# Transposes of the MLP and gating activations moved from TensorE to VectorE 32x32 pieces

### What is the reference?

```python
def squared_relu_mlp(h, w_up, w_down):
    return jnp.square(jax.nn.relu(h @ w_up)) @ w_down

def sgu_mixer(h, w_in, ln_g, ln_b, w_s, b_s, w_out):
    z = jax.nn.gelu(h @ w_in)
    u, v = z[..., :SGU_WIDTH], z[..., SGU_WIDTH:]
    ...                                  # vn: v, layer-normed; sv: vn mixed over tokens by w_s, plus b_s
    gated = u * sv.reshape(B, S, SGU_WIDTH)
    return gated @ w_out

for i in range(DEPTH):
    ...
    h = h + rms_norm(a, g[1])            # a: the mixer of rms_norm(h, g[0])
    c = squared_relu_mlp(rms_norm(h, g[2]), mlp_w_up[i], mlp_w_down[i])
    h = h + rms_norm(c, g[3])
```

### What does the change do?

The TensorE transposes of `s` are gone. For each block, VectorE writes `sT`, 128 partitions by 4 steps by 256 tokens in SBUF, with 16 transposes: each takes 32 partitions of `s` and writes 32 partitions of `sT`, 8 squares of 32x32 in one instruction. Four of them fill one group of 32 partitions of `sT`; after each four VectorE makes one `w_lo` slab. ScalarE then copies all of `sT` to `b_hi` in one instruction, and VectorE takes the difference to `b_lo` in one, where there were two of each. The first block of the next product waits before each pair of slabs for that pair's quarter of `b_lo`. `sT` lies where the gating unit's `ln_b` row was, whose load now comes after the first layer's MLP.

```diff
+        sT = work[:, 0:4 * SEQ].rearrange("p (k n) -> p k n", k=4)
...
 # gpsimd
-            load_row(3, lnb, ln_b[0])
...
             load_row(2, gain[:, :], ln_g[0])
+            load_row(3, lnb, ln_b[0])
...
 # tensor
-            def transpose_s(t, use, ready, count):
-                pe.wait_ge(ready, count)
-                at_least(pe, t_lo, (use - 1) * 4)
-                for k in range(4):
-                    last = nc.tensor.transpose(tb[t][:, k * P:(k + 1) * P], s[:, t, k * P:(k + 1) * P], ident[:, :])
-                last.then_inc(t_filled, 1)
...
+            def first_down(blk, index):
+                for pair in range(PAIRS):
+                    pe.wait_ge(b_ready, index(pair + 1))
+                    for half in range(TOK):
+                        multiply(blk, b_hi, b_lo, pair, half)
...
                     with pe.Fori(1, NB) as j:
-                        plain_block(blk + j, a_hi, a_lo, both(q, j - 1))
-                    down(q, blk + NB, 0, both(q, NB - 1))
+                        plain_block(blk + j, a_hi, a_lo)
+                    first_down(blk + NB, lambda j: b_index(layer, q, j))
...
 # scalar
-            def split_s(t, use, kb0):
-                act.wait_ge(t_filled, use + 1)
-                nc.scalar.activation(b_hi[:, bass.ds(kb0, 4), t * P:(t + 1) * P],
-                                     tb[t][:, :].rearrange("p (k n) -> p k n", k=4), ACT.Copy).then_inc(t_hi, 1)
+            def turned_to_b(n, j):
+                act.wait_ge(s_turned, n + 1)
+                nc.scalar.activation(b_hi[:, bass.ds(j * 4, 4), :], sT, ACT.Copy).then_inc(b_hi_made, 1)
...
                         split_ahead(blk + j, 0)
-                        up_splits(q, j - 1)
-                        for pair in range(1, PAIRS):
-                            split_ahead(blk + j, pair)
+                        split_ahead(blk + j, 1)
+                        s_to_b(q, j - 1)
+                        split_ahead(blk + j, 2)
+                        split_ahead(blk + j, 3)
                         up_evac(blk + j)
...
 # vector
+            def turn_s(dst):
+                for src in range(4):
+                    part = s[src * 32:src * 32 + 32, :, :].rearrange("p t (k n) -> p k t n", n=P)
+                    turned = sT[dst * 32:dst * 32 + 32, :, :].rearrange("p k (t n) -> p k t n", n=P)
+                    last = nc.vector.transpose(turned[:, :, :, src * 32:src * 32 + 32],
+                                               part[:, :, :, dst * 32:dst * 32 + 32])
+                return last
+
+            def turn_to_b(n, j, blk):
+                dve.wait_ge(lo_made, blk * (2 * PAIRS) + 4)
+                for slab in range(4):
+                    last = turn_s(slab)
+                    if slab == 3:
+                        last.then_inc(s_turned, 1)
+                    split_next(blk, slab)
+                dve.wait_ge(b_hi_made, n + 1)
+                at = (slice(None), bass.ds(j * 4, 4))
+                nc.vector.tensor_tensor(b_lo[at], sT, b_hi[at].bitcast(F32), ALU.subtract).then_inc(b_ready, 1)
...
                     with dve.Fori(1, NB) as j:
-                        split_ahead(blk + j, 0)
-                        up_splits(q, j - 1)
-                        for pair in range(1, PAIRS):
-                            split_ahead(blk + j, pair)
+                        s_to_b(q, j - 1, blk + j)      # waits for both squares, then turn_to_b
+                        split_ahead(blk + j, 2)
+                        split_ahead(blk + j, 3)
```

More of the change, by code:

```diff
@@ L55 @@
 T_MLP0 = 2 * UNITS
-T_V = T_MLP0 + 2 * NB * QUARTERS
+T_V = T_MLP0
 T_U = T_V + UNITS
-T_MLP1 = T_U + 2 * NB + UNITS
+T_MLP1 = T_U + UNITS
 TWO_PI = 2 * math.pi
@@ L198, in trunk @@
         squared = sem("squared")
+        s_turned = sem("s_turned")
+        b_hi_made = sem("b_hi_made")
+        b_ready = sem("b_ready")
         y_squared = sem("y_squared")
@@ L246, in product_done, with up_index, b_index, u_index @@
                 eng.wait_ge(slab_used, (blk + 1) * (2 * PAIRS))
+        def up_index(layer, q, j):
+            return (layer * QUARTERS + q) * NB + j
+        def b_index(layer, q, j):
+            return up_index(layer, q, j) + layer * NB
+        def u_index(j):
+            return up_index(0, QUARTERS, j)
         def keys(c):
@@ L519, in mlp @@
             def mlp(base, layer, use0, then):
[L520 to L526, removed]
                 def quarter(q, blk, first, then=None, last=False):
@@ L533, in quarter @@
                     with pe.Fori(1, NB) as j:
-                        plain_block(blk + j, a_hi, a_lo, both(q, j - 1))
-                    down(q, blk + NB, 0, both(q, NB - 1))
+                        plain_block(blk + j, a_hi, a_lo)
+                    first_down(blk + NB, lambda j: b_index(layer, q, j))
                     with pe.Fori(1, NB - 1 if last else NB) as j:
-                        down(q, blk + (NB + j), j, None)
+                        plain_block(blk + (NB + j), b_hi, b_lo)
                     if last:
                         last_block(blk + 2 * NB - 1, then)
[L541 to L549, removed]
                 quarter(0, base, True)
@@ L619, in _ @@
                 (3, 0): [lambda: gate(2)], (3, 1): [lambda: gate(3)]})
-            def u_to_b(j, t):
-                transpose_s(t, j * 2 + (T_U + t), gated, j * 2 + (t + 1))
             with pe.Fori(1, NB) as j:
[L625 to L632, removed]
+                plain_block(j + B_U, a_hi, a_lo)
+            first_down(B_OUT, u_index)
             with pe.Fori(1, NB - 1) as j:
@@ L782, in up_evac, with s_to_b @@
                         up_tile(blk, t)
-                def up_splits(q, j):
-                    for t in range(TOK):
-                        split_s(t, q * (2 * NB) + j * 2 + (use0 + UNITS + t), j * 4)
+                def s_to_b(q, j):
+                    turned_to_b(b_index(layer, q, j), j)
                 def quarter(q, blk, first, last):
@@ L796, in quarter @@
                         split_ahead(blk + j, 0)
-                        up_splits(q, j - 1)
-                        for pair in range(1, PAIRS):
-                            split_ahead(blk + j, pair)
+                        split_ahead(blk + j, 1)
+                        s_to_b(q, j - 1)
+                        split_ahead(blk + j, 2)
+                        split_ahead(blk + j, 3)
                         up_evac(blk + j)
                     split_ahead(blk + NB, 0)
-                    up_splits(q, NB - 1)
-                    for pair in range(1, PAIRS):
-                        split_ahead(blk + NB, pair)
+                    split_ahead(blk + NB, 1)
+                    s_to_b(q, NB - 1)
+                    split_ahead(blk + NB, 2)
+                    split_ahead(blk + NB, 3)
                     if last:
@@ L960, in _ @@
                 split_ahead(j + B_U, 0)
[L961 to L964, removed]
+                split_ahead(j + B_U, 1)
+                turned_to_b(u_index(j - 1), j - 1)
+                split_ahead(j + B_U, 2)
+                split_ahead(j + B_U, 3)
                 u_evac(j)
             split_ahead(B_OUT, 0)
[L967 to L970, removed]
+            split_ahead(B_OUT, 1)
+            turned_to_b(u_index(NB - 1), NB - 1)
+            split_ahead(B_OUT, 2)
+            split_ahead(B_OUT, 3)
             for t in range(TOK):
@@ L1149, in mlp, with s_to_b @@
             def mlp(base, layer, use0, n, then):
-                def up_splits(q, j):
-                    for t in range(TOK):
-                        split_s(t, q * (2 * NB) + j * 2 + (use0 + UNITS + t), j * 4)
+                def s_to_b(q, j, blk):
+                    dve.wait_ge(squared, up_index(layer, q, j + 1) * TOK)
+                    turn_to_b(b_index(layer, q, j), j, blk)
                 def quarter(q, blk, first, last):
@@ L1160, in quarter @@
                     with dve.Fori(1, NB) as j:
-                        split_ahead(blk + j, 0)
-                        up_splits(q, j - 1)
-                        for pair in range(1, PAIRS):
-                            split_ahead(blk + j, pair)
[L1165 to L1168, removed]
+                        s_to_b(q, j - 1, blk + j)
+                        split_ahead(blk + j, 2)
+                        split_ahead(blk + j, 3)
+                    s_to_b(q, NB - 1, blk + NB)
+                    split_ahead(blk + NB, 2)
+                    split_ahead(blk + NB, 3)
                     to_y(blk + NB, 0, not first)
@@ L1394, in _ @@
             with dve.Fori(1, NB) as j:
[L1395 to L1399, removed]
-                apply_gates(j)
[L1401 to L1405, removed]
+                dve.wait_ge(gated, j * TOK)
+                turn_to_b(u_index(j - 1), j - 1, j + B_U)
+                split_ahead(j + B_U, 2)
+                split_ahead(j + B_U, 3)
+                apply_gates(j)
+            dve.wait_ge(gated, NB * TOK)
+            turn_to_b(u_index(NB - 1), NB - 1, B_OUT)
```

(2 more changed lines are left out.)

### Where does the old version spend its time?

The page is one execution under the profiler, slowest core; times in us unless marked ns, Lnnn a source line. Parts: engine busy times, 40 slices in busy tenths (PEclk is TensorE's granted clock), DMA queues, the critical chain, the costliest instruction groups (busy, mean ns, idle before and its releaser), DMA issues.

```text
span 1963.8 us, 26673 instructions
## 1 busy us (share of the span) xinstructions
PE 1952.9 (99%) x8929; PEld 1606.7 (82%) x8929; DVE 1077.1 (55%) x1279; ACT 972.6 (50%) x1339; POOL 6.2 (0%) x23
## 2 busy tenths in 40 slices
PE   9999999999999999999999999999999999999998
PEld 7777888888888888888888888888888888888886
DVE  7666574544454445445767555754544544554454
ACT  7665475435434543454554444654345345434542
POOL 0000000000000000000000000000000000000000
PEclk9999999999999999999999999999999999999999
DMA  7545565565555555555475655565555565555553
GB/s 248 169 149 175 181 221 186 194 194 190 184 188 184 190 194 192 177 187 198 147 255 174 195 177 195 170 212 194 192 175 189 198 192 188 183 198 186 183 191 107
DMA packets 188653, 368.40 MB, mean 188 GB/s; under 512 B 11434, under 2 KB 11572, under 8 KB 187828
## 3 DMA queue, kind: packets, MB, share of 16 engines
q1 hardware_dynamic: 187264, 360.75, 56.2%
q0 software_dynamic: 1040, 6.82, 0.9%
q10 hardware_dynamic: 292, 0.08, 0.0%
HBM read 365.52 MB, written 2.10 MB: 187 GB/s over the span
## 4 chain that ended last, share of the span: by engine, by line
PE 99%; DMA 0%; ACT 0%; DVE 0%; issue 0%; SPq 0%; DVEq 0%; ACTq 0%
PE acc L361 31%; PE acc L363 31%; PE acc L362 31%; PE t L382 2%; PE t L395 1%; PE scores L473 0%; PE o L495 0%; PE scores L361 0%; PE scores L362 0%; PE scores L363 0%; PE t L483 0%; PE scores L607 0%; DMA h<-in_x 0%; PE t L453 0%; PE o L416 0%
## 5 line engine op out<-in xcount | busy, mean ns | idle before, releaser
L989 DVE TENSOR_TENSOR w_lo<-w_raw,w_hi 128x1024 fp32r<-128x1024 f32 x680 | 820.6, 1223 | 624.0 <-ACT w_hi L646 595.1
L646 ACT ACTIVATE w_hi<-w_raw 128x1024 fp32r<-128x1024 f32 x680 | 708.3, 1058 | 616.0 <-PE acc L363 589.2
L361 PE MATMUL acc<-w_hi,a_hi 128*128 128x512 f32 x1408 | 558.8, 397 | 0.4 <-ACT y L743 0.2
L363 PE MATMUL acc<-w_hi,a_lo 128*128 128x512 f32 x1408 | 549.4, 390 | 0.0
L362 PE MATMUL acc<-w_lo,a_hi 128*128 128x512 f32 x1408 | 548.5, 390 | 0.0
L361 PE MATMUL acc<-w_hi,b_hi 128*128 128x512 f32 x1280 | 500.9, 391 | 0.0
L363 PE MATMUL acc<-w_hi,b_lo 128*128 128x512 f32 x1280 | 498.4, 389 | 0.0
L362 PE MATMUL acc<-w_lo,b_hi 128*128 128x512 f32 x1280 | 498.1, 389 | 0.0
L361 PEld LDWEIGHTS acc<-w_hi,a_hi 128*128 128x128 f32 x1408 | 264.4, 188 | 56.4 <-issue 2.9
L363 PEld LDWEIGHTS acc<-w_hi,a_lo 128*128 128x128 f32 x1408 | 264.2, 188 | 56.6
L362 PEld LDWEIGHTS acc<-w_lo,a_hi 128*128 128x128 f32 x1408 | 264.7, 188 | 52.3
(11 more groups left out here) (132 smaller groups left out, 545.9 us busy)
## 6 DMA issues: line engine op xcount, KB each, us to landing
w_raw<-in_mlp_w_up SPq DMA_DIRECT2D x256, 512.0 KB, 4.2
w_raw<-in_mlp_w_down SPq DMA_DIRECT2D x256, 512.0 KB, 4.4
w_raw<-in_sgu_w_in SPq DMA_DIRECT2D x64, 512.0 KB, 4.6
w_raw<-in_attn_w_qkv SPq DMA_DIRECT2D x40, 512.0 KB, 4.7
w_raw<-in_attn_w_o SPq DMA_DIRECT2D x32, 512.0 KB, 4.6
w_raw<-in_sgu_w_out SPq DMA_DIRECT2D x32, 512.0 KB, 4.6
gain<-in_norm_gains POOLq DMA_DIRECT2D x4, 1024.0 KB, 6.1
h<-in_x SPq DMA_DIRECT2D x8, 256.0 KB, 6.5
```

Source lines behind the costliest of these rows:

```text
L361: nc.tensor.matmul(bank[t][:, :], lhsT=x_hi[:, kb, tok], rhs=w1, start=(kb == 0), stop=False)
L363: last = nc.tensor.matmul(bank[t][:, :], lhsT=x_lo[:, kb, tok], rhs=w1, start=False, stop=(kb == KB - 1))
L646: nc.scalar.activation(w_hi[:, i % SLOTS, :], w_raw[:, i % RAW_SLOTS, :], ACT.Copy).then_inc(hi_made, 1)
L989: nc.vector.tensor_tensor(w_lo[:, i % SLOTS, :], w_raw[:, i % RAW_SLOTS, :], w_hi[:, i % SLOTS, :].bitcast(F32), ALU.subtract).then_inc(lo ...
```

### How long did it take before?

| | |
|---|---|
| time, median of 3 runs | 1965.88 us (1964.49 to 1966.45) |
| the profiled execution: time, span | 1965.6 us, 1963.8 us |
| TensorE busy, matmuls | 1952.9 us (99%), 8929 instructions |
| VectorE busy | 1077.1 us (55%) |
| ScalarE busy | 972.6 us (50%) |
| granted clock of TensorE | 0.999 |
| chain that ended last | TensorE 99% |

### What happened to the run time?

Change in run time: -1.4%.

| | before | after |
|---|---|---|
| time | 1965.18 us (1964.16 to 1966.45, 4 runs) | 1938.36 us, middle of 1936.33, 1938.36 and 1938.74 |
| ratio | | 0.986, 95% interval 0.9841 to 0.988 |
| profiled execution: time, span | 1965.6, 1963.8 us | 1938.36, 1936.5 us |

One further run of the changed kernel took 2127.38 us at a granted clock of 0.851, where the others had 0.996 to 0.999, and is left out as a slow run.

The account below looks back on a forecast made before the run. The prediction took TensorE, busy 99% of the span, to bound the kernel. It took 35 us of removed transposes from 1965.9 us, giving 1931 us, and predicted 1931.5 us, range 1927 to 1945.

Parts of the forecast that it names:

- What was removed: TensorE's stream: two groups of four transposes leave each of 36 blocks, saving 0.98 us per block, 35 us in all.
- The price of a turn: VectorE: a 32x256 turn, absent from the trace, comes to about 0.43 us, 6.8 us per block for 16.
- The wait in the second product: First block of second product: turned data ready about 14 us in, needed at 16.3 us; no wait, or little.
- It fits, and stays off the path: VectorE's 17.4 us of work per block fits a 21.75 us block and does not delay TensorE.
- The sum: Whole kernel: 1965.9 us less the 35 us of removed transposes gives 1931 us.
- The strongest way to be slower: VectorE sets the block if turns exceed 0.70 us each; at 1.0 us, about 2106 us; chance of slower 0.09.

### Why was the prediction nearly right, and where it was not?

**The main cause.** The kernel became 27 us faster because 72 groups of four transposes left TensorE's stream, which has no gaps to hide them in. That is worth 0.97 us in each of 36 blocks, 35 us; about 8 us of it came back as two stalls of TensorE, one at the end of the second up block of each MLP, and the slower clock behind them. With transposes that nothing reads put back at the old places, and all else as changed, the kernel took 1968.09 us, 1.002 of before.

**What was removed: right.** The prediction took 0.98 us per block from the distance between equal places of two blocks, and 35 us in all. Of the 36 blocks 32 lost 0.97 us each. The listed duration of a transpose, 270 ns, would have said 288 x 0.27 = 78 us; the distance between starts was the right row to read.

**The price of a turn: right.** No such instruction was in the trace before. It was set at 0.43 us from a 64-element and a 512-element instruction, and took 436 ns. VectorE's work in a steady block was forecast at 17.4 us and was 17.74.

**The wait in the second product: right.** The turned data was forecast ready 14 us into the first block of the second product, needed at 16.3. In a steady quarter it was ready after 15.0 us, and TensorE did not wait.

**"It fits, and stays off the path": wrong in four blocks.** This step compared VectorE's busy time with the length of a block. What has to be compared is a chain that crosses engines: squares, turns, the fourth `w_lo`, a free raw slot, its load (3.65 us in the trace), the last `w_hi`, and only then, in ScalarE's order, the read-out of the accumulator that TensorE needs. In a steady block that read-out ends 1.83 us ahead of TensorE's need and had waited 0.46 us for TensorE, so about 2.3 us are spare. In the second block of an MLP, VectorE starts the turns 6.2 us into the block in place of 1.7, 4.5 us later. That is 2.2 us more than is spare, and 2.2 us is the longest wait for that read-out in TensorE's list, 2.59 us between two starts at the block's end. Then its products started 0.43 us apart for 3.4 us, at half the clock (1.2 in place of 2.4 GHz). Four blocks gave back 8.1 us together. Two kernels show it from both ends. With ScalarE reading the accumulator out ahead of the last `w_hi` in those two places alone, the kernel took 1931.01 us (1930.34 to 1932.22), and the half-speed stretches were gone. With the turns made inside their own partitions, a quarter of the time at the same order, waits and late start, it took 1930.39 us.

**The sum.** 1965.9 - 35 = 1931 us was forecast, 1938.4 us came; the range of 1927 to 1945 holds it. The missing 7 us are the two stalls and their clock, a term that the sum put at nothing; with ScalarE's order mended at those two places the kernel took 1931.01 us.

**The strongest way to be slower.** It was that a turn runs so slowly that VectorE's work exceeds the block, from 0.70 us a turn. Turns did not run slowly. But the bound was too high as well: with 24 turns in place of 16, VectorE worked 21.2 us per block, under 21.76, and the one run of that kernel took 2017.18 us. The 3.5 us of added turns exceed the 2.3 us that are spare ahead of the read-out, and the 1.3 us (16.3 - 15.0) that are spare ahead of the second product's last pair of slabs. Per turn, spread over 16, these are estimated bounds of 0.436 + 2.3 / 16 = 0.58 us and, for the nine first blocks of a second product, 0.436 + 1.3 / 16 = 0.52 us, not 0.70.

**How fast and how far a turn reaches.** The Trainium skill, "Vector Engine (DVE) Microarchitecture Reference", section "3.8 The reshape front-end and per-opcode configuration", has the 32x32 turn sustaining one element per cycle in each lane, and an instruction of up to 32 partitions free to write any group of 32. On the reach the trace agrees: 256 elements took 436 ns across groups and 439 ns within them. The length of a cycle is shown by no run here; what the trace shows is that a turn takes about as long as the 0.43 us read between elementwise instructions of 64 and 512 elements. The Trainium skill, "VectorE: DVE Perf Modes", section "The three transpose paths", tells that VectorE turns 32x32 blocks only, TensorE a full 128x128. The runs go further: 16 instructions of 32x32 squares, each writing one group of 32 partitions from another or the same, together turned two tiles of 128x512 in full, in 7.0 us of VectorE (16 x 436 ns), and were the better choice although TensorE's eight transposes held it up for only 0.97 us, since TensorE had no time to spare.

### What carries over to other kernels?

Where one engine is busy from end to end, price what leaves it by the distance between the starts around it, not by the listed duration. What another engine takes on must fit not only its busy time per block but the chain that runs through it back to the bound engine: add up that chain from block start to the accumulator's release, and to the data that the next product needs, and do so for the block behind a change of stage, where the helpers start late. An in-order engine should free what the bound engine waits for before it prepares what is needed a block later.

### What did the runs show of the hardware that was not expected?

Moving 32x32 pieces to another group of partitions cost nothing beside turning them: 436 ns for 32x256 (425 to 443 over all 576, of which a quarter stay in their group), 439 ns for 128x256 within the groups. The price is that four such instructions do the work of one.

TensorE's stalls cost more than themselves here. In the profiled run of the changed kernel 2.59 and 2.50 us lay between two starts, and both stalls were followed by 3.4 us at a granted clock of 0.51 and 0.53, some 1.7 us of further loss each. With transposes put back at the old places, 1.57 and 1.67 us lay between two starts, and products ran at the full clock behind them. The length of the stall alone does not tell which it will be: with 24 turns in place of 16, the nine waits for `b_lo` had 2.61 to 2.77 us between two starts, and the products behind four of them slowed to 0.43 us apart while those behind the other five did not.
